# Six of the sixteen experts of layer 0 with room for 96 rows, and the small steps around the modulation, the gates and the head norms rearranged

## What was changed

Six experts of layer 0 become MIDDLE: 64 of their 96 rows go in column halves as in a NARROW expert, and the other 32 go on four column groups (gate and up, left and right half of the output, at once); for the product with down the 32 rows go on four groups as two partial sums, which VectorE adds. Three WIDE and seven NARROW experts stay. In layer 0 gate and up are taken chunk by chunk in turn. The modulation sums up to twelve chunks in one bank, VectorE turns it in blocks, and one set of small matmuls folds the groups. The head norms pack their sums in 128 columns instead of 512. The level copies write half of the elements. ScalarE makes the silu of the gate itself. Of the output projection five of eight first halves, the part with `yB`, are started ahead of the HGRN output.

```diff
 WIDE = 128
+MIDDLE = 96
 NARROW = 64
-KINDS = [WIDE, NARROW] * 7 + [WIDE, WIDE]
-SORTED_AT = [15] + [s // 2 + 7 + 1 if KINDS[s] == NARROW else KINDS[:s].count(WIDE) - 1 for s in range(1, 16)]
+KINDS = [MIDDLE, NARROW] * 6 + [WIDE, NARROW, WIDE, WIDE]
+BY_SIZE = [s for kind in (WIDE, MIDDLE, NARROW) for s in range(1, 16) if KINDS[s] == kind] + [0]
+SORTED_AT = [BY_SIZE.index(s) for s in range(16)]
...
-    CAP = (128, 64)
+    CAP = (KINDS[0], 64)
     TILES = (4, 2)
-    LOOPED = (14, 16)
+    MORE = tuple(-(-TILES[l] * P // CAP[l]) - 1 for l in range(2))
+    LOOPED = (12, 16)
...
+    PIECES = ([("gate", 0), ("up", 0), ("gate", 1), ("up", 1), ("dn", 0), ("dn", 1)],
+              [(what, half) for what in PARTS for half in range(2)])
+
     def use(l, job):
...
-        def head_sums(name, squared, squares, roots, R):
+        def head_sums(name, squared, squares, roots, R, between=None):
 
             job = (name, "sum")
             b = open_job(job)
             for hd in range(HEADS):
...
-                    last = pe.matmul(b[32 * j:32 * j + 32, hd * P:(hd + 1) * P], ones[:, 0:32],
-                                     squares[:, hd, j * P:(j + 1) * P], start=True, stop=True,
+                    last = pe.matmul(b[32 * j:32 * j + 32, 0:P], S("silu_pad", 712 - 8 * hd, 32),
+                                     squares[:, hd, j * P:(j + 1) * P], start=(hd == 0), stop=(hd == HEADS - 1),
                                      tile_position=(0, 32 * j))
             close_job(job, last)
+            if between:
+                between()
             pe.wait_ge(sem(roots), 2)
             for j in range(4):
                 job = (name, j)
-                close_job(job, pe.matmul(open_job(job), row_to_all(j), R, start=True, stop=True))
+                b = open_job(job)
+                for hd in range(HEADS):
+                    last = pe.matmul(b[:, hd * P:(hd + 1) * P], row_to_all(j, hd), R, start=True, stop=True)
+                close_job(job, last)
 
...
 
             name = ("ada", l, c)
+            group, i, size = ADA_SETS[l, c]
             wait_weights(pe, name)
             s = slot(name, KT, 512)
-            b = open_job(name)
+            b = open_job(name, 7) if i == 0 else next_in_bank(name, 7)
             for k in range(KT):
                 j = k % 4
-                last = pe.matmul(b[32 * j:32 * j + 32], silu_pad[:, k], s[:, k], start=(k < 4), stop=(k >= 4),
+                last = pe.matmul(b[32 * j:32 * j + 32], silu_pad[:, k, 22 - 2 * i:54 - 2 * i], s[:, k],
+                                 start=(i == 0 and k < 4), stop=(i == size - 1 and k >= 4),
                                  tile_position=(0, 32 * j))
             close_job(name, last)
             last_job[name] = name
-
-        def ada_turn(l, c):
-
-            wait_taken(pe, ("ada", l, c))
-            job = ("adat", l, c)
-            b = open_job(job)
-            for m in range(4):
-                last = pe.matmul(b[:, 2 * m:2 * m + 2], S("ada_rows", m * P, P), S("pick"), start=True, stop=True)
-            close_job(job, last)
+            if i == size - 1:
+                last_job["ada", group] = name
+
+        def ada_fold(group, size):
+
+            wait_taken(pe, last_job["ada", group])
+            b = open_job(("adat", group))
+            for half, turned in enumerate(ada_turned[group]):
+                turned = turned.rearrange("p (m q r) -> p m q r", m=2, q=4)
+                for q in range(4):
+                    last = pe.matmul(b[32 * q:32 * q + 32, 4 * half * size:4 * (half + 1) * size], S("fold"),
+                                     turned[:, :, q, 0:2 * size], start=True, stop=True, tile_position=(0, 32 * q))
+            close_job(("adat", group), last)
 
         pe.wait_ge(sem("silu_c_ready"), 1)
-        for c in range(5):
-            if c < 4:
-                ada_main(0, c)
-            if c > 0:
-                ada_turn(0, c - 1)
+        in_banks(*range(7))
+        for c in range(4):
+            ada_main(0, c)
+        ada_fold(0, 4)
 
         def ada_beside(first):
 
-            def one(m):
-                if first + m > 4:
-                    ada_turn(0, first + m - 1)
-                ada_main(0, first + m)
...
+                    ada_fold(2, 12)
+        in_banks(0, 1, 2, 3)
+
+        def out1_half(n, half, b=None):
+
+            name, m = ("out1", 0, n // 4), n % 4
+            job = ("m1o", name, m)
+            if half == 0:
+                wait_weights(pe, name)
+                open_job(job, b)
+            s, at = slot(name, KT, 512), bank(job)
+            for k in range(4):
+                last = pe.matmul(at, s[:, k + 4 - 4 * half, m * P:(m + 1) * P], (yB, g1)[half][:, k],
+                                 start=(half == 0 and k == 0), stop=(half == 1 and k == 3))
+            if half == 1:
+                close_job(job, last)
+                last_job[name] = job
+
...
-            project("m1o", ("out1", 0, c), lambda k: g1[:, k] if k < 4 else yB[:, k - 4], KT, 4, NTOK)
+        for n in range(8):
+            if n > 4:
+                out1_half(n, 0)
+            out1_half(n, 1)
+        in_banks(*range(8))
 
...
-                    slot_ids(g + 1)
-                    for j, job in enumerate(("gate", "up")):
-                        for half in range(2):
-                            w_ = weights_of(2 * j + half)
+                if l == 0 and kind != WIDE:
+                    if kind == NARROW:
+                        slot_ids(g + 1)
+                    for half in range(2):
+                        pieces = []
+                        for j, job in enumerate(("gate", "up")):
+                            w_ = weights_of(2 * half + j)
+                            pieces.append(w_)
                             if half == 0:
-                                start_job(f"{job}1", it)
-                                whole = start_job(f"{job}0", it)
-                                b = [whole[64 * n:64 * n + 64] for n in range(2)]
+                                if kind == NARROW or job == "up":
+                                    start_job(f"{job}1", it)
+                                start_job(f"{job}0", it)
+                            whole = banks_mem[:, use(l, f"{job}0")[0]]
+                            b = [whole[64 * n:64 * n + 64] for n in range(2)]
                             for k in range(4):
                                 for n in range(2):
                                     last = pe.matmul(b[n], xg[:, par, 4 * half + k, 0:64],
                                                      w_[:, k, 512 * n:512 * n + 512],
                                                      start=(half == 0 and k == 0), stop=(half == 1 and k == 3))
-                                    if half == 1 and k == 3:
-                                        end_job(f"{job}{n}", last)
-                            if half == 0:
+                                    if half == 1 and k == 3 and (n == 1 or kind == NARROW):
+                                        end_job(f"{job}{n}" if kind == NARROW else f"{job}0", last)
+                            if half == 0 and kind == NARROW:
                                 last.then_inc(sem(f"moe{l}_half{j}"), 1)
-                    turn_rows(g + 1)
+                        if kind == NARROW:
+                            continue
+                        if half == 0:
+                            slot_ids(g + 1)
+                            start_job("gate1", it)
+                        rest = banks_mem[:, use(l, "gate1")[0]]
+                        for k in range(4):
+                            for q in range(4):
+                                j, n = q // 2, q % 2
+                                last = pe.matmul(rest[32 * q:32 * q + 32], xg[:, par, 4 * half + k, 64:96],
+                                                 pieces[j][:, k, 512 * n:512 * n + 512],
+                                                 start=(half == 0 and k == 0), stop=(half == 1 and k == 3),
+                                                 tile_position=(0, 32 * q))
+                                if k == 3 and n == 1:
+                                    if half == 0:
+                                        last.then_inc(sem(f"moe{l}_half{j}"), 1)
+                                    else:
+                                        end_job(("gate1", "up1")[j], last)
+                    if kind == NARROW:
+                        turn_rows(g + 1)
                 elif l == 0:
-                    for j, job in enumerate(("gate", "up")):
-                        for half in range(2):
-                            w_ = weights_of(2 * j + half)
+                    for half in range(2):
...
                         if half == 0:
                             last.then_inc(sem(f"moe{l}_half2"), 1)
+                    return
+                if l == 0 and kind == MIDDLE:
+                    hidden = hid.rearrange("p a (m c) -> p a c m", c=4)
```

(153 more changed lines are left out.)

72 lines of the change are left out of this document (35 added, 37 removed).

## What the kernel has to compute

```python
for layer in range(DEPTH):                                  # DEPTH = 2
    mod = (silu(c) @ w_ada + b_ada); mod_c = (silu(c_ctx) @ w_ada + b_ada)      # 1024 -> 6 x 1024 each
    h  = rms_norm(x,  g) * (1 + sc1)  + sh1;  hc = rms_norm(xc, g) * (1 + csc1) + csh1
    y, yc = mixer(h, hc)       # layer 0: HGRN scan (chunked, two directions) beside differential attention,
                               # head norms and silu gate, then concat([ya, yb]) @ w_out
    x = x + g1 * y;  xc = xc + cg1 * yc
    f = routed_moe(concat([h2, hc2]), router, w_gate, w_up, w_down)   # 16 experts, 2 of them for each token
    x = x + g2 * f[:256];  xc = xc + cg2 * f[256:]

def expert_block(rows, e):                                  # the rows that chose expert e
    hid = silu(rows @ w_gate[e]) * (rows @ w_up[e])         # three 1024 x 1024 matrices of each expert
    return hid @ w_down[e]
```

## The kernel as it stood

| what | value |
| --- | --- |
| median time of three executions | 2429.32 us |
| time of the profiled execution | 2430.0 us |
| its span in the profile | 2428.2 us |
| TensorE busy, matmul / weight load | 2188.4 us / 1232.2 us |
| VectorE / ScalarE / GpSimd busy | 709.0 / 408.6 / 48.0 us |
| mean granted clock of TensorE | 0.947 |
| read from and written to HBM | 562.86 MB, 9.70 MB |

### Profiler output for the unedited kernel

One profiled execution on the slowest core, in us unless ns is written; L12 is line 12 of the kernel. 1 busy time (PEld: TensorE's weight loads), 2 busy tenths in 40 slices (PEclk: granted clock), 3 DMA queues, 4 the chain that ended last, 5 costly groups with the idle time before them and its releaser, 6 DMA issues. The chain is left out here.

```text
span 2428.2 us, 25587 instructions
## 1 busy us (share of the span) xinstructions
PE 2188.4 (90%) x10054; PEld 1232.2 (51%) x10054; DVE 709.0 (29%) x1690; ACT 408.6 (17%) x872; POOL 48.0 (2%) x64
## 2 busy tenths in 40 slices
PE   5986998978899999999958989999999899998997
PEld 3443446744544444444445563333333485667886
DVE  2036115932311000101042821111111369631411
ACT  2114000012110110100020621111111223331101
POOL 0000000000000000000010000000000000000000
PEclk8998999989799999999969989999999899998999
DMA  9550124802399999999832028999999932323240
GB/s 362 202 208 1 67 72 169 298 1 75 133 369 390 392 389 392 395 406 408 308 129 86 1 94 368 428 429 429 428 428 429 382 130 89 122 75 128 84 139 18
DMA packets 115007, 573.68 MB, mean 236 GB/s; under 512 B 6080, under 2 KB 20672, under 8 KB 90224
## 3 DMA queue, kind: packets, MB, share of 16 engines
q1 hardware_dynamic: 105568, 545.56, 57.0%
q0 software_dynamic: 5648, 20.47, 2.3%
q10 hardware_dynamic: 3712, 6.56, 0.7%
HBM read 562.86 MB, written 9.70 MB: 236 GB/s over the span
## 5 line engine op out<-in xcount | busy, mean ns | idle before, releaser
L469 PE MATMUL banks<-pages,weight_ring 128*128 128x256 f32 (+1 forms) x2432 | 662.6, 434 | 10.6 <-ACT pages L1347 3.2
L469 PEld LDWEIGHTS banks<-pages,weight_ring 128*128 128x128 f32 x2432 | 467.2, 193 | 204.4 <-issue 145.3
L800 PE MATMUL banks<-weight_ring,pages 128*128 128x512 f32 x576 | 253.9, 599 | 1.9 <-issue 1.9
L1438 ACT ACTIVATE pages<-banks 128x512 f32<-128x512 f32 (+1 forms) x167 | 93.5, 575 | 831.1 <-PE banks L729 193.3
L815 PE MATMUL banks<-weight_ring,pages 128*64 128x512 f32 x1024 | 227.6, 595 | 6.4 <-DMA weight_ring<-in_moe_w_up 5.9
L800 PEld LDWEIGHTS banks<-weight_ring,pages 128*128 128x128 f32 x576 | 108.9, 192 | 139.0 <-issue 139.0
L1626 DVE TENSOR_TENSOR pages<-pages,banks 128x512 f32<-128x512 f32 x41 | 28.2, 688 | 496.9 <-PE banks L815 219.3
L1322 ACT ACTIVATE pages<-banks 128x256 f32<-128x256 f32 (+2 forms) x206 | 87.0, 446 | 471.3 <-PE banks L469 401.7
L1626 DVE TENSOR_TENSOR pages<-pages 128x512 f32<-128x512 f32 (+9 forms) x271 | 163.7, 629 | 8.7 <-DVE pages L1626 2.5
L815 PEld LDWEIGHTS banks<-weight_ring,pages 128*64 128x64 f32 x1024 | 71.1, 137 | 157.6 <-issue 140.9
L1626 DVE TENSOR_TENSOR pages<-banks,pages 128x512 f32<-128x512 f32 (+2 forms) x149 | 85.0, 614 | 220.8 <-PE banks L892 147.6
(11 more groups left out here) (254 smaller groups left out, 1755.5 us busy)
## 6 DMA issues: line engine op xcount, KB each, us to landing
weight_ring<-in_moe_w_gate SPq DMA_DIRECT2D x64, 2048.0 KB, 13.6
weight_ring<-in_moe_w_up SPq DMA_DIRECT2D x64, 2048.0 KB, 14.8
weight_ring<-in_moe_w_down SPq DMA_DIRECT2D x64, 2048.0 KB, 16.0
weight_ring<-in_ada_w SPq DMA_DIRECT2D x24, 2048.0 KB, 10.1
weight_ring<-in_even_w_in SPq DMA_DIRECT2D x18, 2048.0 KB, 19.9
weight_ring<-in_odd_w_in SPq DMA_DIRECT2D x8, 2048.0 KB, 8.9
weight_ring<-in_odd_w_out SPq DMA_DIRECT2D x6, 2048.0 KB, 8.2
weight_ring<-in_odd_w_qkv SPq DMA_DIRECT2D x3, 2048.0 KB, 8.7
```

The source lines that it names most:

```text
L469: last = pe.matmul(b[:, 0:w], s[:, k, m * P:(m + 1) * P], src(k)[:, t0:t0 + w], start=(k == 0), stop=(k == nk - 1))
L800: last = pe.matmul(b, xg[:, par, 4 * half + k], w_[:, k, 512 * n:512 * n + 512], start=(half == 0 and k == 0), stop=(half == 1 and k == 3))
L1438: act.activation(dst, banks_mem[:, use(l, job)[0], 0:n], func).then_inc(moe_taken(l, job, 0)[0], 1)
```

## Measured

Faster: a run takes 3.3% less time than it did.

| | before | after |
| --- | --- | --- |
| median of four executions | 2430.89 us (2425.22 to 2433.21) | 2349.12 us (2348.63 to 2349.68) |
| time of the profiled execution, its span | 2430.0, 2428.2 us | 2348.94, 2347.1 us |
| mean granted clock of TensorE | 0.947 | 0.948 |

The ratio is 0.9668, with a 95% interval of 0.9653 to 0.9683: faster by 81.8 us (medians), where 71 was forecast.

What follows compares the result with a forecast made beforehand. TensorE was taken to set layer 0's expert loop, with transfers close behind. From 2429 us, 35 came off for the loop and 36 for the steps ahead of it, giving 2358 us, range 2325 to 2394.

Steps and rivals of the forecast that it cites:

- six experts of layer 0 with room for 96 rows instead of 128: Layer 0's expert loop: 54 us less TensorE, 42 after extra evictions and waits; loop about 526 us, 35 shorter.
- The steps ahead of the loop: Ahead of layer 0's expert loop: savings together 40 us, of which the DMA-bound start may swallow 4, leaving 36.
- The price of a record: TensorE records in expert loops: 0.437 us at full width, 0.218 on column halves, 0.125 on four groups.
- The transfers as the next limit: Layer 0's expert loop: 211 MB need 494 us at 428 GB/s, close behind TensorE's about 517.
- bubbles from slots of gate and up that come free two at a time: Layer 0's expert loop: releasing gate and up slots in pairs costs some bubbles; loop forecast at about 526 us.
- The modulation: Ahead of the loop: small turning matmuls, 26.1 us on TensorE, nearly all go against three folds with waits: 18 us.
- The predicated copies: Ahead of the loop: 39.2 us of copies halve; VectorE and TensorE share the path, so 10 of 20 us count.
- The first halves of the output projection: Ahead of the loop: five first halves, 17.5 us of records, move into waits: 7 us.
- The norms' shorter reciprocals: Ahead of the loop: 512-wide reciprocals, 6.7 us together, shrink to a quarter: 5 us.

## Looking back

### Why the prediction was right

The kernel takes 2349.12 us where 2358 was forecast, in a range of 2325 to 2394. The largest single cause is the one that was forecast first: six experts of layer 0 with room for 96 rows instead of 128, in a loop that TensorE set. With those six put back to 128 rows and the rest of the change kept, the kernel took 2389.75 us, 40.6 more, and the loop 569.2 us, as before the change. The steps ahead of the loop, several small causes, together give 45.8 us in the profiles, where 36 was forecast.

- **The price of a record** was read from the profile before and held: 0.437 us at full width, 0.22 on column halves, 0.114 to 0.120 on four groups (0.125 was used). The Trainium skill, "TensorEngine Tiling (Array Packing)", section Theoretical Speedup, gives up to 2x for 64 columns and up to 4x for 32; the trace agrees, with 2.0 and 3.8. A 96-row expert took 36.90 us from its first matmul to the next expert's, a 128-row one 45.15. That is 8.25 us for each of six; 9 by the records, less 2 for evictions and waits, had been put in the sum, and the 2 were too much.
- **The transfers as the next limit** were named, and rightly. The forecast took 35 us for the loop: 42 of TensorE's time, less 7 lost to the transfers. Measured were 40.1, from 569.0 to 528.9 us; the 561 us that the forecast began from left out the loop's first 1.5 and last 6.5 us. Both terms were too small and partly offset each other, which is luck: six times 8.25 us are 49.5, of which 9.4 were lost. The second pair of experts ran at TensorE's pace, 59.95 us; from the fourth to the sixth the pairs ran at that of the transfers, 62.8 us at 428 GB/s. With most of the 32 rows' products left out, and the slot of gate let go ahead of that of up, TensorE was busy 41.0 us less in the loop, but the loop was only 7.4 us shorter and its late pairs again 62.8 us. The forecast's reason for the loss, bubbles from slots of gate and up that come free two at a time, shows at one place only: the loop begins with all six weight slots full, and in the changed kernel the first new transfer starts 14.1 us into it, when gate and up are let go together; with gate let go by itself it started after 6.2 us. In the pairs behind the first no bubble shows: the transfers ran at 428 GB/s all through. The Trainium skill, "DMA: Bandwidth & Descriptors", section Where 436 GB/s comes from, puts the ceiling of the SBUF's ports at 435 GB/s and says that for transfers from HBM a limit of about 358 binds; the measured 428, of weights from HBM, lies just under the first and above the second.
- **The modulation** was put at 18 us less 4 for a start bound by transfers. The stretch up to the first projection became 7.7 us shorter (4.1 to 7.7 over the profiles of the changed kernel and of four variants that each undo or leave out one part of the change), and the one with eight chunks beside two projections 6.2. The first products and levels of the scan took 98.3 us with the predicated copies alone put back to all elements, 2.9 less than before the change. That makes 13 to 17 us, where 14 was forecast. Part of the 7.7 goes with the clock: the changed kernel did the fourth modulation chunk and the norm's sums behind it in 1.92 and 1.96 us, at a mean granted clock of 0.94 in the stretch; the kernel before took 3.64 for each (0.86), the variant with the latest start 3.64 and 3.62 (0.81).
- **The predicated copies** were put at 10 us, from a halving of 39.2 us and a path that VectorE and TensorE share. They fell to 25.8 us, and with full copies alone the changed kernel's levels took 6.5 us more. Before the change that path was TensorE's alone, busy 87.98 of 88.00 us; the copies came onto it only when the modulation's small matmuls had left, and count only in the five steps of fourteen that have no modulation chunk beside them.
- **The first halves of the output projection** were the undersized term: 7 us forecast, but with them alone moved back the stretch to the router took 113.4 us instead of 101.1, 12.3 more. Of these, 9.7 us are waits, seen before only as short pieces in the score steps and the head norm, and 2.7 are a longer busy time of TensorE for the same matmuls, at a mean granted clock of 0.91 instead of 0.94.
- **The norms' shorter reciprocals** were put at 5 us. The differential norm's stretch gave 1.6 us, from its sums to the next projection (13.2 to 11.7); the HGRN norm's gave 3.1 (16.2 to 13.0), read where the halves of the output projection were moved back and do not fill it. Together 4.7 us, read from the traces and not tried alone.
- **What no term named**: in the stretch from the scores to the router, 2.8 us are the output projection's 128 matmul records, 58.0 us at a granted clock of 0.95 before and 55.1 at 1.00 with the halves moved back, and 2.1 us the score steps, where a wait for VectorE is gone. Why the clock was higher was not tried.
- **Behind the loop** the profiles show 4.7 us more. That stretch holds no edit. It took 1218.7 us before and 1220.7 to 1224.1 in the five profiles since; with a single profile of the kernel before, what part of this is more than spread stays open.

### What to carry to other kernels

Before taking work from the engine that sets a loop, price the same loop by the second limit: here the transfers, at 377 GB/s of the 428 they reached elsewhere, left room for 12% at most. Of the 49.5 us (9% of the loop) taken from TensorE's pace 40.1 (7%) came out, since the transfers began 14.1 us into the loop and then set the pace of three of its pairs. Where all weight slots are full at the start of a loop, look at when the first one is let go. An operand that fits neither the full width nor half of it can be split into a part on column halves and one on column groups, if rows of the same kernel show that such records run side by side. Work that needs only one of two operands is worth starting in the waits for the other; add up all the short waits of the stretch before putting a size on it, less those that other parts of the same change take away (19.5 us of waits before, 13.0 once the norm and the copies were shorter). And where TensorE is never idle, shorter work of another engine gains only after TensorE's own has become shorter.

### What was not expected of the hardware

Changing from column halves to four groups and back within an expert cost nothing that the trace shows: 32 records on halves and 32 on groups follow each other start to start after 7.02 and 3.57 us (668.98, 676.00, 679.57 us), the pace of the groups by themselves. And a predicated copy of half the elements, in strided pieces, took 0.46 us against 0.70, two thirds and not half.
